# Attention of a diffusion transformer in float32: plain queries' norms applied inside the exponential, and probabilities scaled before they are turned

**Profile.** How to read it: one execution, slowest core, us unless ns; L and a number is a source line. 1 busy time by engine, 2 the same in 40 slices (tenths; PEclk the granted TensorE clock), 3 DMA queues, 4 the chain that set the end, 5 groups by cost and what they waited for, 6 DMA issues and landing times.

```text
span 3027.9 us, 42295 instructions
## 1 busy us (share of the span) xinstructions
PE 2984.7 (99%) x17472; PEld 2604.4 (86%) x17472; DVE 1806.4 (60%) x2615; ACT 859.6 (28%) x1150; POOL 37.3 (1%) x74
## 2 busy tenths in 40 slices
PE   7999999999999999999999999999999999999999
PEld 5888888888998888888888888888889888888887
DVE  5765555766676775656574556566664646554454
ACT  5111111354445421111142111113332332332221
POOL 0000000000000000000000000000000000000000
PEclk9999999999999999999999999999999999999999
DMA  6332323111101332323211223231121211122222
GB/s 268 144 129 103 111 98 110 56 53 56 56 28 57 125 138 100 123 92 116 97 70 70 97 85 123 95 113 69 56 84 42 72 53 70 70 73 94 97 97 83
DMA packets 41064, 278.08 MB, mean 92 GB/s; under 512 B 4368, under 2 KB 5648, under 8 KB 8080
## 3 DMA queue, kind: packets, MB, share of 16 engines
q1 hardware_dynamic: 31024, 205.85, 18.7%
q0 software_dynamic: 9952, 70.98, 6.5%
HBM read 274.72 MB, written 2.10 MB: 91 GB/s over the span
## 4 chain that ended last, share of the span: by engine, by line
PE 93%; DVE 4%; ACT 1%; issue 1%; DMA 1%; SPq 0%; DVEq 0%; ACTq 0%
PE ps L330 30%; PE ps L332 29%; PE ps L331 29%; PE ps L652 1%; PE ps L356 1%; DVE act_buf L1497 1%; DVE xnl L1501 1%; DMA ada_w<-ada 1%; PE ps L344 1%; DVE wl L1413 0%; PE ps L638 0%; PE ps L639 0%; ACT wh L977 0%; ACT xnh L1008 0%; DVE ssum L1476 0%
## 5 line engine op out<-in xcount | busy, mean ns | idle before, releaser
L330 PE MATMUL ps<-xnh,wl 128*128 128x512 f32 (+1 forms) x3040 | 1057.7, 348 | 11.1 <-DVE wl L1413 5.4
L331 PE MATMUL ps<-xnl,wh 128*128 128x512 f32 (+1 forms) x3040 | 1048.4, 345 | 0.0
L332 PE MATMUL ps<-xnh,wh 128*128 128x512 f32 (+1 forms) x3040 | 1047.4, 345 | 0.0
L330 PEld LDWEIGHTS ps<-xnh,wl 128*128 128x128 f32 x3040 | 577.3, 190 | 92.2 <-issue 10.3
L332 PEld LDWEIGHTS ps<-xnh,wh 128*128 128x128 f32 x3040 | 577.1, 190 | 70.1
L331 PEld LDWEIGHTS ps<-xnl,wh 128*128 128x128 f32 x3040 | 577.5, 190 | 67.7 <-issue 1.0
L977 ACT ACTIVATE wh<-raw 128x2048 fp32r<-128x2048 f32 (+2 forms) x176 | 322.7, 1833 | 552.8 <-PE ps L332 552.8
L1413 DVE TENSOR_TENSOR wl<-raw,wh 128x2048 fp32r<-128x2048 f32 (+1 forms) x178 | 393.6, 2211 | 140.7 <-ACT wh L977 140.5
L1572 DVE SCALAR_TENSOR_TENSOR h<-ps,coef,h 128x512 f32<-128x512 f32 x624 | 371.4, 642 | 105.5 <-PE ps L332 104.0
L330 PE MATMUL ps<-hidh,wl 128*128 128x512 f32 (+1 forms) x1232 | 422.2, 343 | 3.3 <-DVE h L1512 3.3
L332 PE MATMUL ps<-hidh,wh 128*128 128x512 f32 (+1 forms) x1232 | 423.3, 344 | 0.0
(11 more groups left out here) (255 smaller groups left out, 2962.4 us busy)
## 6 DMA issues: line engine op xcount, KB each, us to landing
raw<-weights SPq DMA_DIRECT2D x183, 1024.0 KB, 4.8
adaw<-ada POOLq DMA_DIRECT2D x64, 1024.0 KB, 5.1
ada_w<-ada SPq DMA_DIRECT2D x8, 1024.0 KB, 19.1
h<-x_in SPq DMA_DIRECT2D x1, 2048.0 KB, 8.7
c_act<-c_rows POOLq DMA_DIRECT2D x2, 1024.0 KB, 5.8
out<-h SPq DMA_DIRECT2D x8, 256.0 KB, 2.0
h<-x_in SPq DMA_DIRECT2D x1, 1024.0 KB, 28.6
cs<-rope_mla POOLq DMA_DIRECT2D x1, 512.0 KB, 3.7
```

The lines of the kernel that those rows point to most:

```text
L330: mm(dst, lhs[1][rows], rhs[0][rows], start=first, stop=False)
L331: mm(dst, lhs[0][rows], rhs[1][rows], start=False, stop=False)
L332: return mm(dst, lhs[0][rows], rhs[0][rows], start=False, stop=last)
```

**Old kernel.**

- median of 3 runs: 3030.11 us
- the profiled execution's own time, its span: 3029.51 us, 3027.9 us
- PE, PEld busy: 2984.7 us (99%), 2604.4 us (86%)
- DVE, ACT busy: 1806.4 us (60%), 859.6 us (28%)
- chain that ended last: PE 93%, DVE 4%

**Task.**

```python
def mla_qk_norm(q, gain):            # both parts of a head are normed by themselves
    return concat([rms_norm(q[..., :128], gain[:128]), rms_norm(q[..., 128:], gain[128:])])
# queries: 8 heads, 128 plain columns and 64 with a rotary embedding ("rope")
q = mla_qk_norm((rms_norm(cq, q_norm) @ w_uq).reshape(b, t, 8, 192), q_gain)
# keys: 128 plain columns per head and 64 rope columns shared by all heads; values of 128
def attend(q, k, v):
    s = einsum('bqhd,bkhd->bhqk', q, k) * 192 ** -0.5
    return einsum('bhqk,bkhd->bqhd', softmax(s), v)
# tokens attend to 768 keys (tokens and context), context queries to the 256 context keys
```

**Modification.** Plain queries are no longer scaled by their inverse norm ahead of the scores: ScalarE multiplies them by their gain when it takes them out of PSUM, and VectorE splits them there. Their norms are turned into columns (one number per query on its partition) by four small matmuls, and each exponential takes that number as its scale; the row maximum is multiplied by it. Since rope queries enter the same scores, they are scaled by their own inverse norm times the plain query's root. The order of the items is plain queries, rope queries, keys; three spreads are left of five. The inverse row sums now scale the probabilities themselves on VectorE, and TensorE turns them with its transposition and the identity.

```diff
                 if q < 4:
                     for kc in range(6):
                         if kc == 4 and n >= 1:
                             pe.wait_ge(pt_ready, c.next(pt_ready))
-                        ins = mm(ps[:, 4 + kc // 4, (kc % 4) * P:(kc % 4) * P + P], p_row(n)[:, kc * P:kc * P + P],
-                                 nrm[:, 2, d * P:d * P + P], start=True, stop=True)
+                        ins = nc.tensor.transpose(ps[:, 4 + kc // 4, (kc % 4) * P:(kc % 4) * P + P],
+                                                  p_row(n)[:, kc * P:kc * P + P], ident)
                         if kc in (3, 5):
                             ins.then_inc(pt_full, 1)
                 else:
                     for kc in range(2):
                         for i in range(2):
-                            ins = mm(ps[:, 4, kc * L + i * P:kc * L + i * P + P], p_row(n)[:, i * L + kc * P:i * L + kc * P + P],
-                                     nrm[:, 2, (d + i) * P:(d + i) * P + P], start=True, stop=True)
+                            ins = nc.tensor.transpose(ps[:, 4, kc * L + i * P:kc * L + i * P + P],
+                                                      p_row(n)[:, i * L + kc * P:i * L + kc * P + P], ident)
                     ins.then_inc(pt_full, 2)
...
+                def head_sums(hh):
+
+                    pe.wait_ge(item_sq, c.next(item_sq))
+                    ins = quarter_sums(7, L, item_sqs[hh], T, hh == 0, hh == 1, of_head[hh])
+                    if hh:
+                        ins.then_inc(item_ms, 1)
+
+                def turned_std():
+
+                    pe.wait_ge(q_std_done, c.next(q_std_done))
+                    for rows, at, cols, mat in ((slice(0, P), 0, slice(0, P), quarter),
+                                                (slice(0, 64), 8, slice(P, P + 64), quarter),
+                                                (slice(64, P), 8, slice(0, 64), next_quarter),
+                                                (slice(0, P), 16, slice(64, 64 + P), quarter)):
+                        ins = mm(ps[rows, 7, 448 + at:456 + at], q_std[:, cols], mat, start=True, stop=True)
+                    ins.then_inc(q_turned, 1)
+
+                def value(t):
...
-                project(0, lambda k: w(s0, k * 384 + 256), cq, 3)
+                project(0, lambda k: w(s0, k * 384), cq, 3)
                 if first:
                     item_sum(4, 0, pre_sq[:, 1, :])
                     turned_half(pre_kv[:, 3, :], 5)
                 else:
                     pe.wait_ge(w_ready[s0], c.next(w_ready[s0]))
                 added()
-                project(1, lambda k: w(s0, k * 384), cq, 3)
-                item_sum(1, L, item_sqs[0], mat=ones64)
-                turned_half(item_rows[0], 0)
+                project(1, lambda k: w(s0, k * 384 + 128), cq, 3)
                 if first:
                     pe.wait_ge(item_v, c.next(item_v, 2))
                     item_spread(1)
                     pe.wait_ge(item_rot, c.next(item_rot))
-                added()
+                    pe.wait_ge(item_v, c.next(item_v))
+                added(4)
+                head_sums(0)
+                project(2, lambda k: w(s0, k * 384 + 256), cq, 3)
+                head_sums(1)
                 pe.wait_ge(w_ready[s1], c.next(w_ready[s1]))
-                project(2, lambda k: w(s1, k * 512), ckv, 2)
-                item_sum(3, L, item_sqs[1])
+                pe.wait_ge(item_ready, c.next(item_ready, 3 if first else 1))
+                project(3, lambda k: w(s1, k * 512), ckv, 2)
+                item_sum(5, L, item_sqs[0], mat=ones64)
+                turned_half(item_rows[0], 4)
+                pe.wait_ge(item_ready, c.next(item_ready))
+                project(4, lambda k: w(s1, k * 512 + P), ckv, 2)
+                turned_std()
+                item_sum(1, L, item_sqs[1])
+                pe.wait_ge(item_rot, c.next(item_rot))
+                value(0)
                 if first:
-                    pe.wait_ge(item_v, c.next(item_v))
                     pe.wait_ge(heads_full, 16)
-                added()
                 item_spread(0, heads=True)
-                pe.wait_ge(item_rot, c.next(item_rot))
-                project(3, lambda k: w(s0, k * 384 + 128), cq, 3)
-                item_sum(5, L, item_sqs[0])
+                item_sum(3, L, item_sqs[0])
+                value(1)
                 pe.wait_ge(item_v, c.next(item_v))
                 item_spread(1)
-                project(4, lambda k: w(s1, k * 512 + P), ckv, 2)
-                item_sum(1, L, item_sqs[1])
+                pe.wait_ge(v_ready, c.next(v_ready))
+                value(2)
                 pe.wait_ge(item_v, c.next(item_v))
                 item_spread(0)
-
-                def value(t):
-
-                    for tc in (2 * t, 2 * t + 1):
-                        at = 256 * (tc % 2)
-                        for k in range(2):
-                            ins = three(ps[:, 4 + t % 2, at:at + 256], ckv(k, tc * P, P), w(s1, k * 512 + 256, 256),
-                                        k == 0, k == 1)
-                    ins.then_inc(v_full, 1)
-                value(0)
-                item_sum(3, L, item_sqs[0])
-                pe.wait_ge(item_v, c.next(item_v))
-                item_spread(1)
-                value(1)
-                pe.wait_ge(v_ready, c.next(v_ready))
-                value(2)
-                pe.wait_ge(item_ready, c.next(item_ready, 4 if first else 3))
+                pe.wait_ge(item_ready, c.next(item_ready, 3 if first else 2))
                 scores(0, *TILES[0])
-                pe.wait_ge(item_v, c.next(item_v))
-                item_spread(0)
                 scores(1, *TILES[1])
...
             def take(n_item, between=None):
 
                 act.wait_ge(item_full, c.next(item_full))
-                fn(item_sqs[n_item % 2], both(n_item), ACT.Square)
+                ins = fn(item_sqs[n_item % 2], both(n_item), ACT.Square)
+                if n_item < 2:
+                    ins.then_inc(item_sq, 1)
                 if between is not None:
                     root(*between)
-                if n_item:
-                    ins = fn(item_rows[n_item], both(n_item), ACT.Copy)
+                if n_item < 2:
+                    fn(qn[:, 0, n_item, :], both(n_item), ACT.Identity, scale=v("qg_nope")).then_inc(item_hi, 1)
+                elif n_item == 2:
+                    fn(item_rows[0], both(n_item), ACT.Identity, scale=v("qg_rope")).then_inc(item_sq, 1)
                 else:
-                    ins = fn(item_rows[n_item], both(n_item), ACT.Identity, scale=v("qg_rope"))
-                ins.then_inc(item_sq, 1)
+                    fn(item_rows[n_item - 2], both(n_item), ACT.Copy).then_inc(item_sq, 1)
 
             def root(dim, bank, at=L, n_ms=1, buf=0):
...
             def exponent(n, hh, q):
                 act.wait_ge(max_done, c.next(max_done))
                 b = n % 2
-                if q < 4:
-                    flat = ps[:, 2 * b:2 * b + 2, :].rearrange("p b t -> p (b t)")
-                    ins = fn(p_row(n), flat[:, 0:T], ACT.Exp, bias=row[:, 0, b, 0:1], accum_out=row[:, 1, b, 0:1])
-                else:
-                    for i in range(2):
-                        ins = fn(p_row(n)[:, L * i:L * i + L], ps[:, 2 * b + i, 0:L], ACT.Exp, bias=row[:, 0, b, i:i + 1],
-                                 accum_out=row[:, 1, b, i:i + 1])
+                for i in range(1 if q < 4 else 2):
+                    at = Q_AT[q + i] + hh
+                    src = ps[:, 2 * b:2 * b + 2, :].rearrange("p b t -> p (b t)")[:, 0:T] if q < 4 else ps[:, 2 * b + i, 0:L]
+                    n_key = T if q < 4 else L
+                    ins = fn(p_row(n)[:, L * i:L * i + n_key], src, ACT.Exp, bias=row[:, 0, b, i:i + 1], scale=q_inv[:, at:at + 1],
+                             accum_out=row[:, 1, b, i:i + 1])
...
+                if not first:
+                    sqrt_table()
                 take(0)
                 take(1)
-                root(ROPE, 1)
-                take(2, (NOPE, 3, L, 1, 1))
                 if first:
                     hi(krr[:, 0, :], pre_kv[:, 3, :])
+                take(2)
+                act.wait_ge(item_ms, c.next(item_ms))
+                fn(q_std, ps[:, 7, L:L + T // 4], ACT.Sqrt, bias=eps[:, 0:1], scale=1.0 / NOPE).then_inc(q_std_done, 1)
+                take(3, (ROPE, 5))
+                take(4, (NOPE, 1, L, 1, 1))
+
+                def value(t):
+                    act.wait_ge(v_full, c.next(v_full))
+                    fn(vv[0][:, 2 * t:2 * t + 2, :], two_tiles(4 + t % 2), ACT.Copy).then_inc(v_hi, 1)
+                value(0)
+                root(NOPE, 3)
                 act.wait_ge(item_v, c.next(item_v))
                 for hh in range(2):
                     own = slice(ROPE * hh, ROPE * hh + ROPE)
                     ins = fn(qrr[own, hh, :], item_rows[0][own], ACT.Copy)
                 ins.then_inc(item_hi, 1)
-                take(3, (NOPE, 5))
```

(177 more changed lines are left out.)

**Outcome.** About level: a run takes 0.2% less time than it did.

The kernel after takes 3023.84 us (median of 14 runs, 3022.0 to 3026.45) against 3030.02 us for the kernel before beside it: a ratio of 0.998 with an interval of 0.9973 to 0.9987. It is 6.2 us faster, where 13 us were forecast.

The account below looks back on a forecast made before the run. TensorE was taken to bound attention until VectorE becomes the limit. About 8 us a pair saved on TensorE, cut by VectorE and new waits to 3 to 4 us, gives 13 us over four pairs: 3017 us, range 3006 to 3027.

Parts of the forecast that it names:

- The transposition halves the turn: Turning a tile of 128 queries in attention holds TensorE 1.32 us; transposition halves it, saving about 6 us a pair.
- VectorE takes back part of it: Attention: VectorE's added work, 0.5 us a tile; first four tiles gain almost nothing, later ones most of 3 us.
- The norms gain about 1 us a pair: Projections and norms stage: open rope and key chain adds 1 to 2 us of waits, leaving about 1 us gain.
- Per pair 3 to 4 us, 13 us in all: Attention: 3 to 4 us saved per pair of heads, 13 us over four pairs.
- The slower side: Attention: transposition no faster than matmul, VectorE's work, key chain delay tiles; 1.5 us a pair lost, 3036 us; chance 0.08.

**Why the prediction was half right.**

The attention gained about what was forecast (14.7 us where 13 were expected), and the loss of the rest of the kernel was not foreseen at all. The main cause of the small result: the change widened a table of constants by 34 columns, which moved the hidden activations of all four feed-forward blocks by 128 bytes, and the same matmuls read them more slowly there. Three of 512 columns took 699.2 ns from start to start instead of 689.2, which makes the down projections of the four blocks 6.8 us longer. The kernel before with nothing but the wider table took 3039.62 us against 3030.77 us; the change with the old addresses took 3014.62 us. A gain of 16.2 us and a loss of 8.9 us make 7.3 us; 6.2 us were measured. Of the loss outside the down projections, some 0.9 us are the retention's reads of its own moved states; the rest, in part at places where the granted clock differs from trace to trace, is not settled.

- **The step that failed** is one that the prediction never wrote down: that everything outside the attention costs what it did. Its sum had a term for each stage of a pair, and an unspoken zero for 2600 us of other code. That zero measured 7 to 9 us: with the hidden activations alone moved by 128 bytes, the kernel before took 3037.46 us against 3029.99 us, and with the wider table alone it took 8.9 us more. The whole change has it in one line, the table's new width (N_MATS from 2 * P + 74 to 2 * P + 108); the part of the diff that is printed leaves that line out.
- **The transposition halves the turn**: held. 0.63 us a tile against 1.32 us, in six recorded matmuls for twelve. With a matmul by the identity in its place, at the old addresses, the kernel took 3033.56 us, 18.9 us more than the 3014.62 us with the transposition. The Trainium skill (TensorE: Matmul & The Clock Gate, Terms) calls the transposing mode four times faster for float32; this trace has a factor of two between the turn by transposition and the turn by matmul, and the measurement decides.
- **VectorE takes back part of it**: held, with the sizes forecast. Scaling 768 columns takes 0.62 us (0.6 forecast), the product 0.16 us (0.2 forecast). The first four tiles gained nothing (14.11 against 13.87 us), the others gained 3.07 us (15.05 against 18.12 us, 3 forecast). The waits of TensorE in the attention after:

```profile
PE ps L657 <- DVE xnl L1824: 7.7, 10, 1.3
PE ps L362 <- DVE xn_plain L1762: 3.8, 4, 1.0
PE ps L336 <- ACT nrm L1243: 2.1, 4, 0.5
PE ps L657 <- DVE wl L1829: 1.7, 4, 0.5
```

  Those ahead of the turns (L657) are for VectorE's split of the tile before, not for the scaled probabilities: VectorE is late as a whole, and the bank comes free late.
- **The norms gain about 1 us a pair**: failed, though small. The stage of the items went from 28.74 to 28.42 us, and the kernel with the new turn alone has a pair in 81.59 us, with both changes in 81.76 us. Over the whole attention the norms cost 2.0 us: 370.49 us with the turn alone, 372.52 us with both changes at the old addresses. With both at the old addresses TensorE waits for 16.8 us in it, with the turn alone for 8.6 us, most of it here (L651 is its turn, L356 its spread):

```profile
PE ps L651 <- DVE xnl L1797: 5.4, 8, 1.1
PE ps L356 <- DVE irms L1728: 2.3, 4, 0.7
```

  Of the 8.2 us more, 3.8 us are waits for the rope and key chain (L362) and 3.7 us stand ahead of the turns; that the product with each maximum causes the latter is likely, but was not tested. The two spreads that were saved are worth less than these waits.
- **Per pair 3 to 4 us, 13 us in all**: a pair fell by 4.14 us (85.90 to 81.76), a little more than forecast. That the sum came so near is partly luck: by itself the turn gained 17.2 us in the attention, more than the 3 us a pair at most that were forecast for it, and the norms lost 2.0 us, where 1 us of gain a pair was forecast. The change with the old addresses was 16.2 us faster as a whole; in its profiled execution 1.3 us of that come with a half clock that it did not have behind the attention. Why it had none is not settled.
- **The slower side** (transposition no faster than a matmul, 3036 us) was placed near in time: with the turn by a matmul and the old addresses the kernel took 3033.56 us, though a pair lost 0.45 us and not 1.5. It was the wrong rival to name; an unchanged stage was not among the candidates.

**What to carry to other kernels.**

Read a diff for what it does to the memory map as well: a wider persistent tile moves all that is allocated behind it, and stages that it never names can lose much of what the stage that it is for gains. Compare the starts of the same instruction at several places of both traces; a difference that grows through untouched code can point to a common operand, and one pad or one moved tile tests it. Where two parts of a change are made together, run one alone: here the turn was the whole gain, and the larger rewrite of the norms cost 2.0 us.

**What the runs showed of the hardware.**

The distance of matmuls depends on the address of the operand that streams in. The same float32r matmuls of 512 columns, with the same weights in place, took per three 689.2 ns with the hidden activations at the address of before, 697.7 ns 64 bytes further and 699.0 ns 128 bytes further. The matmuls of the retention that stream its states are a second case: 687.3 ns at the address of before, 700.0 ns 128 bytes further (109 groups in each trace). The means hide a spread: of single groups of the hidden activations, moved by 128 bytes, some gain 7 ns and some lose 17, while two kernels that have them at the same address agree to 1 ns in almost every group. The Trainium skill (SBUF — State Buffer, Operand start alignment) says that an operand has to start on a multiple of its element size, and that this is about legality, not speed; all three places here keep to that multiple, and they differ in speed. Which bits of the address matter was not found.

Six transpositions of 128 x 128 float32 hold TensorE for 0.63 us, 105 ns each, though each is recorded with some 270 ns.
